# Moving a recurrence and two of four complex rotations from VectorE to GpSimd in a decoder's S5 and latent-attention stage

## The chip, the cores and the metric

The kernel runs on 1 core of one Trainium2 chip. The metric is the device time of one execution in microseconds (us), from its start to its end.

## The reference, cut to what matters

One inference step of a two-layer decoder, for a prompt of 256 tokens and 32 sample tokens (8 requests of 4). Layer 0 has two kinds of attention and a PEER mixer (experts chosen per token). Layer 1, where the change lies, has an S5 state space beside a latent attention (MLA) over cached pages, then an output projection and a second PEER mixer:

```python
# S5: 512 channels in 32 groups, one complex state of 64 per group (2048 states)
s[t] = abar * s[t-1] + bu[t]          # complex; 256 steps for the prompt, 4 for each request
y = Re(C s) + D u ; z = gelu(y) ; out_c = z * sigmoid(z @ w_glu + b_glu)
# MLA of the samples: 8 heads over 1024 cached positions (8 pages of 128) and the new tokens
p = softmax(mask((q_nope . k_nope + q_pe . k_pe) * scale)) ; out_d = p @ v
x = x + concat(out_c, out_d) @ w_out ; x = x + peer(rms_norm(x))
```

## The kernel before

All engines' programs are written by hand, with semaphores between them; each engine runs its own list of instructions strictly in order, and a wait holds up whatever stands behind it on that engine. The DMA queues of SP, ScalarE (ACT) and GpSimd (POOL) are fed from the same lists.

**The prompt's scan.** The 2048 complex states are cut into four quarters g = 0..3, each a pair (re, im) of tiles of 128 partitions x 1024 (4 blocks of 256 steps). TensorE makes the inputs `BU[g]` (`states_in(g)`, 16 matmuls, copied out by ACT). A complex scan is turned into two real ones: VectorE (DVE) rotates the inputs into a turning frame (`states_turn(g)`, L2311: `cmul` with the table `E`, 6 operations of 128x1024 over the tiles `s5_turns`, `s5_states`, `s5_tmp`, `s5_turned`), scans 8 blocks (`states_scan(g)`, L2315, L2318), and turns back (`states_turn_back(g)`, L2322, four operations of 128x1024 and two small ones), then raises `quarter_ready`. TensorE multiplies by C (`states_out(g)`), DVE adds D u (`out_of_states(g)`, L2350) and raises `y_ready`.

**The samples' recurrence.** `sample_states` (L2334) on DVE: 4 steps over 8 requests; each step has two complex halves of three operations and two adds, all of 128x128. It raises `samples_ready`, for which `sample_states_out` on TensorE waits.

**The latent attention of the samples** runs in two rounds r = 0, 1 of four requests. `latent_scores(r)` on TensorE (L1285) needs the transposed latents `CKPT` and rotary keys `KPP0`; DVE turns them into `S_SD` and raises `sd_scores` (`latent_scores` L2373); ACT takes the exponential; TensorE transposes it (`latent_turn`), ACT copies; TensorE multiplies by the values `CKPV` (`latent_values`, L1317); DVE scales (`latent_out`).

**Pages.** `pages_of` (L438, L439) issues 8 DMAs for one request, one a page. Round 0: SP loads requests 0 and 1, POOL 2 and 3. Round 1's latents: after `quarter_ready` 2, SP loads request 4 and half of 7 (12 DMAs), POOL 6 and the other half of 7 (12), ACT 5 (8). The values of request 3 are loaded by POOL after `sd_scores` 1, and those of requests 5 and 6 by SP.

The orders that matter, written out by hand:

- DVE: `absorbed_queries`, `sample_states`, `latent_scores(0)`, sample output, turn 0, scan 0, back 0, turn 1, `latent_out(0)`, output 0, scan 1, back 1, turned output, turn 2, output 1, scan 2, back 2, `latent_scores(1)`, turn 3, scan 3, `latent_out(1)`, output 2, back 3, output 3.
- TensorE: `states_in(2)`, `latent_scores(0)`, `sample_states_out`, `latent_turn(0)`, `latent_values(0)`, `states_out(0)`, `states_in(3)`, `states_out(1)`, `latent_scores(1)`, `latent_turn(1)`, `latent_values(1)`, `states_out(2)`, `states_out(3)`, the GLU, the output projection.

In the tables below L1700 is the helper `TT` (a two-input DVE operation, after which DVE waits for its end), L1706 `STT`, L709 the helper `mm` of TensorE, L1391 ACT's copy from PSUM, L2389 the last reduction of `latent_scores` on DVE, L648 and L653 two subtractions that POOL does in the PEER part.

Of the kernel before, what the change touches and what calls it, by code (L numbers as in the profile page):

```python
# [13 lines left out]
ALU = mybir.AluOpType  # L14
# [5 lines left out]
P = 128  # L20
# [118 lines left out]
def build(nc, I, O, stop=4):  # L139
    ctx = ExitStack()  # L140
    with ctx:
# [301 lines left out]
        def _(sp):  # L443
# [14 lines left out]
            for c in range(4):  # L458
                load(W_IN0[:, 2 * c:2 * c + 2, 0:512], I["ev_w_in"][:, 2 * c:2 * c + 2, 0:512], f"w_in0_piece{c}")
# [50 lines left out]
            if live(2):  # L510
                load(W_QS[0][0], I["peer_w_q"][0, :, :, 0:512], "w_q_loaded0")

            def peer_loads(l):

                sp.wait_ge(sem("x_updated"), 2 * l + 1)
                for n in range(4):
                    if n >= 1:
                        load(W_QS[l][n], I["peer_w_q"][l, :, :, 512 * n:512 * n + 512], f"w_q_loaded{n}")
                    if n % 2 == 0:
                        load(KEYS2[n // 2], I["peer_k"][l, :, PH * (n // 2):PH * (n // 2) + PH, :], f"keys_loaded{n // 2}")  # L520
# [31 lines left out]
            if live(3):  # L552
# [50 lines left out]
                pages_of(sp, CKPT[7][:, 0:4], I["pool_ckv"][:, :, 0:P], 7, "latents_loaded1", 0, 4)  # L603
# [8 lines left out]
            if live(4):  # L612

                sp.wait_ge(sem("oc_ready"), 4)
                sp.wait_ge(sem("pages_used"), 4)
                load(W_QS[1][0], I["peer_w_q"][1, :, :, 0:512], "w_q_loaded0")
                peer_loads(1)
# [11 lines left out]
        def _(pool):  # L629
# [12 lines left out]
            v_rows = I["peer_v"].rearrange("l a b d -> (l a b) d")  # L642

# [47 lines left out]
        def _(pe):  # L691
# [126 lines left out]
            def peer(l):  # L818
# [12 lines left out]
                for m in range(2 * PH):  # L831
                    if m % 4 == 0:
                        pe.wait_ge(sem(f"w_q_loaded{m // 4}"), 16 * (l + 1))
# [181 lines left out]
            for t, n in IN_ORDER:  # L1015
# [5 lines left out]
                for c in range(KC):  # L1021
                    if n == 0 and c % 2 == 0:
                        pe.wait_ge(sem(f"w_in0_piece{c // 2}"), 16)
                    ins = pe.matmul(bank[:, :], HT[:, c, t * P:t * P + P], W_IN0[:, c, 512 * n:512 * n + 512], start=(c == 0), stop=(c == KC - 1))  # L1024
# [144 lines left out]
            def odd():  # L1169
# [95 lines left out]
                states_in(2)  # L1265
# [72 lines left out]
                latent_scores(0)  # L1338
                sample_states_out()
# [35 lines left out]
        def _(act):  # L1375
# [71 lines left out]
            def peer(l):  # L1447
# [124 lines left out]
            def odd():  # L1572
# [73 lines left out]
                pages_of(act, CKPT[5], I["pool_ckv"][:, :, 0:P], 5, "latents_loaded1")  # L1646
# [25 lines left out]
        def _(dve):  # L1672
# [535 lines left out]
            def odd():  # L2208
# [125 lines left out]
                def sample_states():  # L2334
                    dve.wait_ge(sem("bu_ready"), 4)
                    ab = [bc(par[11], 2, DEC_B), bc(par[12], 2, DEC_B)]
                    prev = [S0[:, k] for k in range(2)]
                    for n in range(DEC_T):
                        now = [BUS[:, k, :, n:NS:DEC_T] for k in range(2)]
                        tm = [STMP[:, k] for k in range(4)]  # L2340
                        cmul([tm[0], tm[1]], ab, prev, [tm[2], tm[3]])
                        for k in range(2):
                            TT(now[k], now[k], tm[k], ALU.add)
                        prev = now
                    for k in range(2):
                        step(dve.tensor_copy(LASTS[:, k], BUS[:, k, :, DEC_T - 1:NS:DEC_T]))
                    settle()
                    say("samples_ready")

# [78 lines left out]
                states_turn(3)  # L2428
# [188 lines left out]
```

## Time and profile before

| | |
|---|---|
| median of 3 runs | 2369.81 us (2369.67 to 2374.76) |
| the profiled execution's own time | 2364.29 us |
| its span, first to last instruction | 2362.6 us |
| busy: TensorE, DVE, ACT, GpSimd | 2023.3, 1199.5, 651.1, 982.2 us |
| mean granted TensorE clock | 0.932 |

The span is what the trace shows; the rest of the profiled execution's time lies around it. Busy time is a mean over stages with different limits, so a stage is read by its own rows: by which instruction waits for which, and what ended last.

### The profile page before, as it was taken

The page shows a single profiled execution, that of the slowest core. Times are in us where ns is not written, and L with a number is a line of the kernel's source. Part 1 is how long each engine was busy: PE and PEld are TensorE (multiplying, and loading weights), DVE is VectorE, ACT ScalarE, POOL GpSimd, SP SyncE. Part 2 cuts the span into 40 slices and gives each one's busy share as a digit, 9 for nine tenths or more (in the row PEclk, how much of TensorE's full clock was granted, in tenths as well). Part 3 has the DMA queues.
Part 4 walks back from the last instruction along what each step waited for, and adds up shares of the span by engine and source line. Part 5 has one row for each costly group of instructions (what it writes and reads, how often), then busy time and mean ns, then how long its engine had stood idle before and what let it go on. Part 6 is the DMA issues. An engine that isn't in the chain of part 4 may idle for free.

```text
span 2362.6 us, 38222 instructions
## 1 busy us (share of the span) xinstructions
PE 2023.3 (86%) x14225; PEld 1485.4 (63%) x14225; DVE 1199.5 (51%) x3489; ACT 651.1 (28%) x977; POOL 982.2 (42%) x832
## 2 busy tenths in 40 slices
PE   9887999999998668889798468999999986777777
PEld 4554799999997333333356236999999983323332
DVE  2553499633333433578456953998133343333333
ACT  1331245555552000112124012454555530000000
POOL 0011368850003666666511301678600026666665
PEclk9899999999999788999998689999999998889888
DMA  6454424445556999999942234244445469999998
GB/s 233 186 202 172 152 82 160 158 163 162 169 162 226 342 361 391 358 338 353 342 142 57 81 126 152 64 154 159 162 162 169 162 196 357 353 357 359 368 361 319
DMA packets 176794, 529.89 MB, mean 224 GB/s; under 512 B 22018, under 2 KB 49187, under 8 KB 176099
## 3 DMA queue, kind: packets, MB, share of 16 engines
q0 software_dynamic: 86912, 309.64, 36.0%
q1 hardware_dynamic: 88546, 217.30, 27.4%
q8 instruction: 114, 1.87, 0.3%
q14 instruction: 70, 0.57, 0.1%
q10 hardware_dynamic: 1152, 0.52, 0.1%
HBM read 524.69 MB, written 2.69 MB: 223 GB/s over the span
## 4 chain that ended last, share of the span: by engine, by line
PE 67%; DVE 9%; POOL 7%; issue 5%; another core or an unknown queue 5%; DMA 4%; ACT 2%; SPq 0%; DVEq 0%; POOLq 0%; ACTq 0%
PE bank L882 10%; PE bank L884 10%; PE bank L883 10%; PE bank L709 9%; PE bank L946 9%; PE bank L922 4%; POOL u_low L653 3%; POOL v_slot L662 3%; PE bank L964 3%; DMA v_slot<-in_peer_v,v_rows 3%; PE bank L1024 2%; DVE i_one_hot L2004 2%; PE bank L911 1%; PE bank L941 1%
## 5 line engine op out<-in xcount | busy, mean ns | idle before, releaser
L662 POOL DMA_INDIRECT v_slot<-in_peer_v,v_rows x417 | 395.9, 949 | 691.9 <-PE bank L884 441.1
L882 PE MATMUL bank<-h_parts,u_high 128*128 128x288 f32 x2048 | 607.2, 296 | 7.4 <-POOL u_low L653 5.8
L883 PE MATMUL bank<-h_parts,u_high 128*128 128x288 f32 x2048 | 604.4, 295 | 0.0
L884 PE MATMUL bank<-h_parts,u_low 128*128 128x288 f32 x2048 | 602.8, 294 | 0.0
L882 PEld LDWEIGHTS bank<-h_parts,u_high 128*128 128x128 f32 x2048 | 384.1, 188 | 11.4 <-POOL u_low L653 9.4
L884 PEld LDWEIGHTS bank<-h_parts,u_low 128*128 128x128 f32 x2048 | 385.7, 188 | 0.0
L883 PEld LDWEIGHTS bank<-h_parts,u_high 128*128 128x128 f32 x2048 | 384.6, 188 | 0.0
L1452 ACT CAST u_high<-u_slot 128x1024 fp32r<-128x1024 f32 x256 | 269.2, 1052 | 399.5 <-PE bank L884 240.9
L653 POOL TENSOR_TENSOR u_low<-u_slot,u_high 128x1024 fp32r<-128x1024 f32 x120 | 320.4, 2680 | 94.1 <-ACT u_high L1452 93.8
L946 PE MATMUL bank<-v_slot,weight_columns 128*32 128x512 f32 x1412 | 276.9, 688 | 54.3 <-DMA v_slot<-in_peer_v,v_rows 35.0
L1984 DVE TENSOR_TENSOR u_low<-u_slot,u_high 128x1024 fp32r<-128x1024 f32 x136 | 166.7, 1226 | 274.6 <-ACT u_high L1452 274.6
L946 PE MATMUL bank<-v_slot_of_columns,weight_columns 128*32 128x512 f32 x636 | 242.6, 668 | 63.9 <-DVE weight_columns L2011 52.5
L1997 DVE TENSOR_SCALAR i_one_hot<-bank,keep 128x512 f32<-128x512 f32 x144 | 108.0, 751 | 316.9 <-remote 199.7
L2004 DVE SCALAR_TENSOR_TENSOR i_one_hot<-keep,i_pairs,bank 128x128 f32<-128x128 f32 x576 | 165.5, 344 | 134.6 <-PE bank L922 63.1
L922 PE MATMUL bank<-hidden_rows,i_one_hot 128*128 128x128 f32 x1152 | 173.4, 294 | 24.2 <-DVE i_one_hot L1997 13.1
L922 PEld LDWEIGHTS bank<-hidden_rows,i_one_hot 128*128 128x128 f32 x1152 | 153.2, 203 | 52.5 <-issue 30.7
L1482 ACT ACTIVATE hidden_rows<-bank 128x288 f32<-128x288 f32 x256 | 181.3, 708 | 10.4 <-PE bank L884 10.3
L662 POOL DMA_INDIRECT v_slot_of_columns<-in_peer_v,v_rows x159 | 151.3, 952 | 65.9 <-issue 45.4
L946 PEld LDWEIGHTS bank<-v_slot,weight_columns 128*32 128x32 f32 x1412 | 53.5, 118 | 157.7 <-issue 154.4
L648 POOL TENSOR_TENSOR w_q_low<-w_q,w_q_high 128x1024 fp32r<-128x1024 f32 x24 | 57.2, 2393 | 195.5 <-ACT w_q_high L1462 195.5
L946 PEld LDWEIGHTS bank<-v_slot_of_columns,weight_columns 128*32 128x32 f32 x636 | 41.6, 115 | 138.5 <-issue 75.2
L1548 ACT ACTIVATE key_squared<-bank 128x512 f32<-128x512 f32 x64 | 38.3, 599 | 304.8 <-PE bank L964 251.3
(371 smaller groups left out, 2420.7 us busy)
## 6 DMA issues: line engine op xcount, KB each, us to landing
u_slot<-in_peer_ut SPq DMA_DIRECT2D x256, 512.0 KB, 3.5
w_q<-in_peer_w_q SPq DMA_DIRECT2D x8, 2048.0 KB, 16.9
region<-in_cache_a_kt SPq DMA_DIRECT2D x8, 960.0 KB, 11.0
region<-in_cache_a_v SPq DMA_DIRECT2D x8, 960.0 KB, 12.4
v_slot<-in_peer_v,v_rows POOLq DMA_INDIRECT x417
region<-in_ev_w_in SPq DMA_DIRECT2D x3, 2048.0 KB, 15.7
region<-in_pool_kv POOLq DMA_DIRECT2D x32, 128.0 KB, 3.2
region<-in_pool_kv SPq DMA_DIRECT2D x32, 128.0 KB, 3.1
```

The lines of the kernel that those rows point to most:

```text
L653: pool.tensor_tensor(ULOW[e % 4], US[e % 4], UHIGH[high_slot(e)].bitcast(F32), ALU.subtract).then_inc(sem("u_split_by_pool"), 1)
L662: pool.indirect_dma_start(out=VS[l][slot], out_offset=None, in_=v_rows, in_offset=bass.IndirectOffsetOnAxis(ap=IDX[:, at:at + 1], axis=0)) ...
L709: ins = pe.matmul(out, lhsT, rhs, start=(n == 0), stop=(n == len(pairs) - 1))
L882: pe.matmul(bank, uh, HR[:, 0, c, :], start=(c == 0), stop=False)
L883: pe.matmul(bank, uh, HR[:, 1, c, :], start=False, stop=False)
L884: ins = pe.matmul(bank, ul, HR[:, 0, c, :], start=False, stop=(c == KC - 1))
L922: ins = pe.matmul(out, OH1[:, q % 2, i, :], HID[:, :, hidden_column(t), :], start=True, stop=True)
L946: ins = pe.matmul(banks[6 - 2 * kind + h][32 * i:32 * i + 32, :], WZ[:, 4 * (q % 4) + i, 31 - j:63 - j], slots[i][:, 512 * h:512 * h + 512 ...
L1452: act.copy(UHIGH[high_slot(e)], US[e % 4]).then_inc(sem("u_high"), 1)
L1482: act.activation(HID[:, e // ROWS, :, e % ROWS], banks[4 + e % 4][:, 0:NT], ACT.Gelu_apprx_tanh).then_inc(sem("gelu_done"), 1)
L1984: dve.tensor_tensor(ULOW[e % 4], US[e % 4], UHIGH[high_slot(e)].bitcast(F32), ALU.subtract).then_inc(sem("u_split_by_dve"), 1)
L2004: step(dve.scalar_tensor_tensor(out=OH1[:, q % 2, i, :], in0=iota, scalar=I2T[:, t:t + 1], in1=banks[2 + q % 2][:, i * P:i * P + P], op0=A ...
```

## The change

1. `sample_states` leaves DVE and is written out on POOL, behind POOL's round-0 latents: 34 operations of 128x128 (the same 4 steps; sums in another order), with a wait for the engine's own results three times a step.
2. The turns of quarters 1 and 3 (`states_turn`) leave DVE and become `quarter_turn(1)` and `quarter_turn(3)` on POOL, 6 operations of 128x1024 each, in three pairs with a wait behind each pair. `quarter_turn(1)` stands behind `sample_states` and ahead of POOL's loads of the values of request 3; `quarter_turn(3)` stands at the end of POOL's part, behind a wait for `y_ready` 3. DVE waits for `turns_by_pool` 1 ahead of scan 1 and for `turns_by_pool` 2 ahead of scan 3.
3. DVE's order: turn 0 goes ahead of the sample output; scan 1 goes ahead of `latent_out(0)` and output 0.
4. TensorE's order: `latent_scores(0)` goes ahead of `states_in(2)`. ACT's order stays.
5. Round 1's latents behind `quarter_ready` 2: POOL's 12 DMAs are shared out, so SP has 16 (requests 4 and 7) and ACT 16 (5 and 6).
6. Two sets of four semaphores are merged into one (names and counts only).

```diff
@@ GpSimd
+            def quarter_turn(g):
+                pool.wait_ge(sem("bu_ready"), 8 * (g + 1) + 4 * (g // 2))
+                cos, sin = (E[g // 2][:, k, 4 * (g % 2):4 * (g % 2) + 4, :] for k in range(2))
+                re, im = BU[g][:, 0], BU[g][:, 1]
+                out = XR2[g % 2]
+                pool_step(pool.tensor_tensor(out[1], cos, im, ALU.mult))
+                pool_step(pool.tensor_tensor(out[0], cos, re, ALU.mult))
+                pool_settle()
+                pool_step(pool.tensor_tensor(im, sin, im, ALU.mult))
+                pool_step(pool.tensor_tensor(re, sin, re, ALU.mult))
+                pool_settle()
+                pool_step(pool.tensor_tensor(out[0], out[0], im, ALU.add))
+                pool_step(pool.tensor_tensor(out[1], out[1], re, ALU.subtract))
+                pool_settle()
+                pool.nop().then_inc(sem("turns_by_pool"), 1)
+
+            def pool_step(ins):
+                nstep[0] += 1
+                ins.then_inc(sem("pool_step"), 1)
+            def pool_settle():
+                pool.wait_ge(sem("pool_step"), nstep[0])
+
+            def sample_states():
+                pool.wait_ge(sem("s5_factors_made"), 3)
+                pool.wait_ge(sem("tbls_then_odd_small_loaded"), 48 + 16 * 16)
+                pool.wait_ge(sem("bu_ready"), 20)
+                by = [bc(S5P[:, 11], 2, DEC_B), bc(S5P[:, 12], 2, DEC_B)]
+                prev = [S0[:, k] for k in range(2)]
+                for n in range(DEC_T):
+                    now = [BUS[:, k, :, n:NS:DEC_T] for k in range(2)]
+                    tm = [STMP[:, k] for k in range(4)]
+                    pool_step(pool.tensor_tensor(tm[0], by[0], prev[0], ALU.mult))
+                    pool_step(pool.tensor_tensor(tm[1], by[0], prev[1], ALU.mult))
+                    pool_step(pool.tensor_tensor(tm[2], by[1], prev[1], ALU.mult))
+                    pool_step(pool.tensor_tensor(tm[3], by[1], prev[0], ALU.mult))
+                    pool_settle()
+                    pool_step(pool.tensor_tensor(now[0], now[0], tm[0], ALU.add))
+                    pool_step(pool.tensor_tensor(now[1], now[1], tm[1], ALU.add))
+                    pool_settle()
+                    pool_step(pool.tensor_tensor(now[0], now[0], tm[2], ALU.subtract))
+                    pool_step(pool.tensor_tensor(now[1], now[1], tm[3], ALU.add))
+                    pool_settle()
+                    prev = now
+                for k in range(2):
+                    pool_step(pool.tensor_copy(LASTS[:, k], BUS[:, k, :, DEC_T - 1:NS:DEC_T]))
+                pool_settle()
+                pool.nop().then_inc(sem("samples_ready"), 1)
...
                 for b in (2, 3):
                     pages_of(pool, CKPT[b], I["pool_ckv"][:, :, 0:P], b, "latents_loaded_by_pool0")
+                sample_states()
+                quarter_turn(1)
 
                 pool.wait_ge(sem("sd_scores"), 1)
                 pages_of(pool, CKPV[3], I["pool_ckv"][:, :, P:2 * P], 3, "values_loaded_by_pool0")
...
-                pool.wait_ge(sem("quarter_ready"), 2)
-                pages_of(pool, CKPT[6], I["pool_ckv"][:, :, 0:P], 6, "latents_loaded_by_pool1")
-                pages_of(pool, CKPT[7][:, 4:8], I["pool_ckv"][:, :, 0:P], 7, "latents_loaded_by_pool1", 4, 4)
+                pool.wait_ge(sem("y_ready"), 3)
+                quarter_turn(3)
@@ SP
-                pages_of(sp, CKPT[7][:, 0:4], I["pool_ckv"][:, :, 0:P], 7, "latents_loaded1", 0, 4)
+                pages_of(sp, CKPT[7], I["pool_ckv"][:, :, 0:P], 7, "latents_loaded1")
@@ TensorE
-                states_in(2)
...
                 latent_scores(0)
+                states_in(2)
                 sample_states_out()
@@ ACT
-                pages_of(act, CKPT[5], I["pool_ckv"][:, :, 0:P], 5, "latents_loaded1")
+                for b in (5, 6):
+                    pages_of(act, CKPT[b], I["pool_ckv"][:, :, 0:P], b, "latents_loaded1")
@@ DVE
                 absorbed_queries()
-                sample_states()
                 dve.wait_ge(sem("ot1_prompt"), 2)
                 dve.wait_ge(sem("tbl0_then_tbldn_loaded"), 32)
                 latent_scores(0)
+                states_turn(0)
                 out_of_sample_states()
-                states_turn(0)
                 states_scan(0)
                 states_turn_back(0)
-                states_turn(1)
+                dve.wait_ge(sem("turns_by_pool"), 1)
+                states_scan(1)
                 latent_out(0)
                 out_of_states(0)
-                states_scan(1)
                 states_turn_back(1)
...
                 latent_scores(1)
-                states_turn(3)
+                dve.wait_ge(sem("turns_by_pool"), 2)
                 states_scan(3)
```

## Rows read from the trace of the kernel before

**Rows 1.** The page: the chain that ended last, share of the span by engine.

```profile
PE 67%; DVE 9%; POOL 7%; issue 5%; another core or an unknown queue 5%; DMA 4%; ACT 2%; SPq 0%; DVEq 0%; POOLq 0%; ACTq 0%
```

**Rows 2.** Busy time by stretch: length, then PE, PEld, DVE, ACT, POOL, PEclk, DMA.

```profile
1303.00:1347.00 44.00, 19.77 (x207) 12.42 (x208) 41.02 (x59) 5.69 (x13) 16.61 (x32) 0.58 0.25 66
```

**Rows 3.** The chain that ended last, in order of time: start, length, what.

```profile
1360.07 2.09 DMA ckv_t_pages<-in_pool_ckv
...
1363.25 5.69 PE bank L1297 x32
...
1376.82 4.34 PE bank L1326 x72
1381.45 4.58 PE bank L709 x32
1386.06 0.49 DVE s_out L1706
```

**Rows 4.** DVE's instructions in order of time: start, length, operation.

```profile
1290.26 0.62 DVE L1700 TENSOR_TENSOR s_sample_tmp<-s_par,s_state 128x128 f32<-128x128 f32 x2 [0.24 <-DVE ring L2369]
...
1303.36 1.52 DVE L1700 TENSOR_TENSOR mla_sample_scores<-key_scale,bank 128x512 f32<-128x512 f32 x2 [0.25 <-DVE s_last_sample L2346]
...
1309.29 1.10 DVE L1706 SCALAR_TENSOR_TENSOR s_out<-s_in,s_skip,bank 128x32 f32<-128x32 f32 x4
1310.63 2.48 DVE L1700 TENSOR_TENSOR s_tmp<-s_turns,s_states 128x1024 f32<-128x1024 f32 x2 [0.25 <-DVE s_out L1706]
...
1318.19 4.77 DVE L2318 TENSOR_TENSOR_SCAN s_tmp<-s_par,s_turned 128x256 f32<-128x256 f32 x8
...
1346.66 0.16 DVE L2330 TENSOR_TENSOR s_last_prompt<-s_states 128x4 f32<-128x4 f32 x1
...
1372.17 0.15 DVE L1703 TENSOR_SCALAR region<-region 128x1 f32<-128x1 f32 x1
```

**Rows 5.** DVE groups by shape, 1288 to 1393 us: busy time, mean ns of one.

```profile
L1700 DVE TENSOR_TENSOR s_sample_tmp<-s_par,s_sample_states 128x128 f32<-128x128 f32 x12 | 4.6, 387 | 0.4
...
L1700 DVE TENSOR_TENSOR s_sample_tmp<-s_sample_tmp 128x128 f32<-128x128 f32 x8 | 2.3, 292 | 0.3
```

**Rows 6.** TensorE's and ACT's instructions, by start.

```profile
1320.79 3.64 PE L1326 MATMUL bank<-ckv_pages,mla_sample_probs_t 128*32 128x128 f32 x64 [8.05 <-DMA ckv_pages<-in_pool_ckv]
...
1334.99 3.56 PE L1231 MATMUL bank<-s_in,s_b_t 32*128 32x256 f32 x16
...
1290.87 0.59 ACT L1391 COPY out_t<-bank 128x512 f32<-128x512 f32 x1 [0.18 <-ACT out_t L1391]
```

**Rows 7.** Page loads on the queues of POOL, SP and ACT, by start.

```profile
1281.64 0.54 POOL L439 DMA_DIRECT2D ckv_t_pages<-in_pool_ckv  x1 [0.61 <-issue]
...
1310.41 0.54 POOL L439 DMA_DIRECT2D ckv_pages<-in_pool_ckv  x1 [28.24 <-issue]
...
1346.38 0.54 POOL L439 DMA_DIRECT2D ckv_pages<-in_pool_ckv  x1 [0.62 <-issue]
...
1261.28 17.23 SPq L439 DMA_DIRECT2D ckv_t_pages<-in_pool_ckv  x16
...
1347.86 7.74 ACTq L439 DMA_DIRECT2D ckv_t_pages<-in_pool_ckv  x8
```

**Rows 8.** POOL's two-input operations, alone and in the PEER part.

```profile
1457.27 9.30 POOL L648 TENSOR_TENSOR w_q_low<-w_q,w_q_high 128x1024 fp32r<-128x1024 f32 x4 [95.77 <-ACT w_q_high L1462]
...
1584.97 4.46 POOL L653 TENSOR_TENSOR u_low<-u_slot,u_high 128x1024 fp32r<-128x1024 f32 x1
```

**Rows 9.** DVE beside POOL's operations; in the first row DVE had begun first.

```profile
386.77 2.29 DVE L1700 TENSOR_TENSOR top_equal<-sel_ab_f,keep 128x2048 f32<-128x2048 f32 x1
...
1582.78 4.39 DVE L1700 TENSOR_TENSOR top_equal<-top_equal,top_index 128x2048 f32<-128x2048 f32 x1
...
1603.07 2.40 DVE L1949 CAST top_index<-region 128x256 f32<-128x256 uint32 x1
1605.38 2.42 DVE L1950 TENSOR_SCALAR sel_ab<-region 128x128 uint32<-128x128 uint32 x1
```

More of the change, by code:

```diff
@@ L458, in _ @@
             for c in range(4):
-                load(W_IN0[:, 2 * c:2 * c + 2, 0:512], I["ev_w_in"][:, 2 * c:2 * c + 2, 0:512], f"w_in0_piece{c}")
+                load(W_IN0[:, 2 * c:2 * c + 2, 0:512], I["ev_w_in"][:, 2 * c:2 * c + 2, 0:512], f"w_in0_piece_then_w_q_loaded{c}")
             load(iota, I["iota"], "const_then_w_uq_loaded")
@@ L510, in _ @@
             if live(2):
-                load(W_QS[0][0], I["peer_w_q"][0, :, :, 0:512], "w_q_loaded0")
+                load(W_QS[0][0], I["peer_w_q"][0, :, :, 0:512], "w_in0_piece_then_w_q_loaded0")
             def peer_loads(l):
@@ L517, in peer_loads @@
                     if n >= 1:
-                        load(W_QS[l][n], I["peer_w_q"][l, :, :, 512 * n:512 * n + 512], f"w_q_loaded{n}")
+                        load(W_QS[l][n], I["peer_w_q"][l, :, :, 512 * n:512 * n + 512], f"w_in0_piece_then_w_q_loaded{n}")
                     if n % 2 == 0:
@@ L615, in _ @@
                 sp.wait_ge(sem("pages_used"), 4)
-                load(W_QS[1][0], I["peer_w_q"][1, :, :, 0:512], "w_q_loaded0")
+                load(W_QS[1][0], I["peer_w_q"][1, :, :, 0:512], "w_in0_piece_then_w_q_loaded0")
                 peer_loads(1)
@@ L642, in _ @@
             v_rows = I["peer_v"].rearrange("l a b d -> (l a b) d")
+            nstep = [0]
+            def quarter_turn(g):
[13 more added lines that the diff above has]
+                pool.nop().then_inc(sem("turns_by_pool"), 1)
@@ L832, in peer @@
                     if m % 4 == 0:
-                        pe.wait_ge(sem(f"w_q_loaded{m // 4}"), 16 * (l + 1))
+                        pe.wait_ge(sem(f"w_in0_piece_then_w_q_loaded{m // 4}"), 16 * (l + 2))
                     if m == 4:
@@ L1022, in _ @@
                     if n == 0 and c % 2 == 0:
-                        pe.wait_ge(sem(f"w_in0_piece{c // 2}"), 16)
+                        pe.wait_ge(sem(f"w_in0_piece_then_w_q_loaded{c // 2}"), 16)
                     ins = pe.matmul(bank[:, :], HT[:, c, t * P:t * P + P], W_IN0[:, c, 512 * n:512 * n + 512], start=(c == 0), stop=(c == KC - 1))
@@ L1287, in latent_scores @@
                         pe.wait_ge(sem("qabs_ready"), 1)
-                    pe.wait_ge(sem(f"latents_loaded{r}"), 16 * (4 * PAGES + 4 * r))
-                    pe.wait_ge(sem(f"latents_loaded_by_pool{r}"), 16 * (4 * PAGES - 4 * r))
+                    pe.wait_ge(sem(f"latents_loaded{r}"), 16 * (4 + 2 * r) * PAGES)
+                    pe.wait_ge(sem(f"latents_loaded_by_pool{r}"), 16 * (4 - 2 * r) * PAGES)
                     for lat in (True, False):
@@ L1460, in w_q_high @@
                     if m % 4 == 0:
-                        act.wait_ge(sem(f"w_q_loaded{m // 4}"), 16 * (l + 1))
+                        act.wait_ge(sem(f"w_in0_piece_then_w_q_loaded{m // 4}"), 16 * (l + 2))
                     act.copy(W_QHIGH[m % 4], W_QS[l][m // 4][:, :, m % 4 * P:m % 4 * P + P]).then_inc(sem("w_q_high"), 1)
@@ L2332, in states_turn_back @@
                     say("quarter_ready")
[L2334 to L2348, printed above, removed]
                 def out_of_states(g):
```

## The prediction, made before the changed kernel was run

> **What bounds the kernel now.** I read the page first. Over the whole span TensorE carries the chain that ended last (PE 67%) and DVE 9% of it [rows 1]; most of it is the PEER part, which the change leaves alone. The change touches one stage, about 1282 to 1409 us, so I read that stage alone: its busy time, the chain, then each engine in order of time. Times without a unit are us from the span's start. Between 1303 and 1347 DVE is busy 41.0 of 44.0 us and TensorE 19.8, at a mean granted clock of 0.58 [rows 2]. So DVE sets the first half, and work taken off it looks like a gain there.
>
> The chain says something else of the second half. It goes through a page's DMA at 1360.07, then TensorE's scores of round 1 at 1363.25 (L1297), and only then DVE; `sd_scores` 2 is raised at 1372.3 [rows 3, 4], behind the last step of DVE's scores at 1372.17. From there: the values at 1376.82 (L1326), `states_out(2)` at 1381.45 (L709), and DVE's output 2 at 1386.06 [rows 3], 13.7 us after `sd_scores` 2. Turn 3 and scan 3 lie beside that: 7.56 + 4.8 = 12.4 us from 1372.4, done at 1384.8, ahead of 1386.06. So the end of the stage follows `sd_scores` 2, and I ask only when that comes; behind it I keep 13.7 us and all that follows.
>
> **What is removed.** From DVE the recurrence, 1290.26 to 1303.1, 12.8 us, and turn 1, which is like turn 0 from 1310.63 to 1318.19, 7.56 us [rows 4], both ahead of the point where `sd_scores` 2 is set. Turn 3, another 7.56, is worth nothing, since it ends beside the 13.7 us above; its price afterwards is what counts. The semaphore names cost nothing (no instruction is added). If all else stood still, the first half would gain 20.4.
>
> **What POOL pays.** A 128x1024 subtraction takes POOL 9.30/4 = 2.33 us [rows 8], DVE's takes 1.24 (2.48 for two) [rows 4]. A turn on POOL is 6 x 2.33 = 14.0. Its 128x128 operations the trace does not show. Lower bound: the size's share, 2.33/8 = 0.29. Upper bound: DVE's own small operations, 0.29 (packed) and 0.39 (with stride) [rows 5], times 2.33/1.24 = 1.9, so 0.55 and 0.73; with 6 packed and 28 strided ones 23.7 us. Between 34 x 0.29 = 9.9 and 23.7 I take the middle, 17 (0.5 each), plus 13 waits for its own results, put at 0.1 each by choice: 18.3. POOL is free for it at 1282.2 [rows 7], so `samples_ready` would come at 1300.5. [...]
>
> **What DVE pays while POOL works.** This is the term that decides. In the PEER part both engines run two-input operations at once. DVE's 128x2048 operation takes 2.29 when it is first, and 4.39 when a POOL operation is under way; POOL's, 2.33 alone, takes 4.46 [rows 8, 9]. They alternate: each runs whole while the other waits, and each POOL operation costs DVE 4.39 - 2.29 = 2.1. That DVE does not wait for its results between two operations does not help: a cast at 1603.07 and the operation started behind it at 1605.38 take 2.40 and 2.42, each held up by one POOL operation [rows 9]. A turn on POOL laid beside DVE's turns, scans and back turns, all of two SBUF inputs, so costs DVE 6 x 2.1 = 12.6 us, where it saves 7.56. Bounds: 0 (no such wait with these tiles) and 6 x 2.33 = 14.0. I take 12.6, the nearest row by far: same engines, same kinds. For the scan no row shows it; a product, a cast and a scalar operation were all held up, so I take the scan as held up too, and price the other case as a rival. DVE's score operations read one input from PSUM; I let them run free, a choice. The Trainium skill (SBUF — State Buffer, Who interferes with whom) says that a VectorE instruction with two SBUF inputs and a GpSimd instruction that reads SBUF exclude each other for the whole instruction. By that rule, with which rows 8 and 9 agree, the scan is held up and the score operations are not.
>
> **First half.** `latent_scores(0)` on DVE can begin when ACT has copied the prompt's output, 1290.87 + 0.59 and its signal, so 1291.7 [rows 6]. With all of TensorE's products there DVE took 5.8 for it, 1303.36 to 1309.15, just ahead of the sample output at 1309.29; waiting for TensorE, in round 1, it was 9.1 behind TensorE's start at 1363.25 [rows 3, 4]. I take 7.0: `sd_scores` 1 at 1298.7, 10.4 earlier. DVE starts turn 0. POOL has some 4 small operations left; they alternate with 4 of DVE's 6, about 1.5 a pair: `samples_ready` 1304.7. Turn 1 starts; two more pairs at 3.3 end turn 0 at 1311.3. The sample output (one input in PSUM) 1.3: 1312.6. Scan 0 meets the 3.5 POOL operations that are left, 4.8 + 3.5 x 2.1 = 12.2: 1324.8. Back 0 takes 5.0: `quarter_ready` 1 at 1329.9, before at 1328.0 (1310.63 + 7.56 + 4.8 + 5.0). POOL ends turn 1 near 1323 (6 x 2.33, plus its own waits, 4). Scan 1 follows at once, to 1334.7.
>
> Behind turn 1 stands POOL's load of the values of request 3. Before, it started at 1310.41 and the values' matmuls waited for it until 1320.79, 10.4 later [rows 6, 7]. Now 1323 + 10.4 = 1333.4; values 4.5, then `states_out(0)` about 6 (7.0 before, up to 1334.99; `states_out(2)` took 4.6) [rows 3, 6]: 1344. DVE waits for it some 8 us behind scan 1, then output 0 (0.7) and back 1 (5.0): `quarter_ready` 2 at 1349.9. Before it was 1346.9 [rows 4]. The account: 10.4 and 7.6 gained; 12.4 lost to POOL's operations (1.0 small ones, 4.1 in turn 0, 7.4 in scan 0), 8.6 to the late values: 3 us later. TensorE's reordering costs nothing: `states_in(2)` (as much as `states_in(3)`, 3.56 [rows 6]) and its copies now stand ahead of the exponential on ACT, which puts that off by some 4 us, far from 1333.
>
> **Second half.** Turned output 0.6, turn 2 7.6, output 1 0.7: scan 2 could start at 1358.8. POOL needs 36.5 from its first load of values to its last (32 issues, 1310.41 to 1346.92) [rows 7]: 1323 + 36.5 = 1359.6, just when `y_ready` 3 has come. So its turn 3 falls wholly on scan 2 and back 2: 9.8 + 12.6 = 22.4, `quarter_ready` 3 at 1381.2. The latents: 16 issues on SP take 17.2 where 12 take three quarters of that, 12.9, ACT's 16 about 15.5 (8 took 7.74) [rows 7], landing 2 later: 1349.9 + 0.8 + 17.3 + 2 = 1370, TensorE's scores by 1376. They are there before DVE; that edit is hidden, and would cost up to 4.3 if DVE were early. DVE's scores 5.9: `sd_scores` 2 at 1387.1, before 1372.3: 14.8 later. Scan 3 finds turn 3 done.
>
> **The sum.** The profiled execution took 2364.29, its span 2362.6; 2364.3 + 14.8 = 2379.1 there. The median shown is 5.5 above it, 2369.81, and the forecast goes by it: 2384.6.
>
> **The rivals.**
> *Cheap or dear small operations.* Same mechanism, other bound. At 0.29 the recurrence ends at 1293, turn 1 starts under the scores and blocks only about 3.4 operations; `quarter_ready` 2 at about 1337.7, but turn 3 still blocks scan 2 and back 2: 2.7 later than before, 2372.5. At the upper bound `samples_ready` slips to about 1316 and all behind by as much: 24 later, 2394.
> *The scan isn't held up.* Then a POOL operation or two pass under each scan: 9 later, 2379.
> *The two engines don't disturb each other.* For it: no row shows these tiles. Against: every overlap in rows 9. Then `quarter_ready` 2 comes at 1342.2, limited by request 3's values, not by DVE; the latents land at 1362.3, TensorE needs 9.1 (1363.25 to 1372.3): 1371.3, 1 earlier, 2368.8, no change.
> *Faster.* One mechanism: POOL's turn 1 is over before DVE's turn 0 has begun, because small operations cost 0.29 or less and nothing is held up; the values of request 3 land by 1317, `quarter_ready` 2 at 1333.7, `sd_scores` 2 at 1362.8: 9.5 earlier, 2360.3. It decides from turn 1 ending by about 1310 together with a turn 3 that delays scan 2 and back 2 by under 5.
>
> **Chances and range.** Held up as above 0.70 (own range 2372.5 to 2394), scan free 0.12, no disturbance 0.10, faster 0.08. What the measurement can tell from no change is about 0.2%, 4.7 us. Slower: 0.64 of the first, 0.10 of the second: 0.74. Same 0.15, faster 0.11 (a little of the third goes each way). The range reaches to the undisturbed case and to near the upper bound: 2368 to 2393.
>
> **What the profile after would show.** POOL's 128x128 operations at 0.3 to 0.7 us, `samples_ready` near 1305. POOL's 128x1024 operations 3.3 long in place of 2.33 beside DVE, and DVE's 1.24 grown to 3.3, its scans from 0.6 to 2.7. The values' matmuls (L1326) near 1333, with DVE idle ahead of output 0. POOL's turn 3 upon scan 2 and back 2, `quarter_ready` 3 near 1381, `sd_scores` 2 near 1387, 13.7 us from there to output 2. The forecast is wrong if DVE's operations keep 1.24 beside POOL's, or if POOL's turn 3 falls where DVE reads PSUM or is idle.

## The result, and the profile after

The change made the kernel slower: 2387.81 us (median of 16 executions, 2377.28 to 2396.95) against 2374.16 us for the kernel before in the same job (16 executions). The ratio of the runs is 1.0064, with a 95% interval of 1.0048 to 1.008 (the two medians divided give 1.0057). The forecast was 2384.6 over 2369.81, a ratio of 1.0062. The profiled execution after took 2392.0 us, its span 2390.3 us, at a mean granted clock of 0.925 (before 2364.29, 2362.6 and 0.932).

The two spans differ by 27.7 us, and most of that arose ahead of the changed stage. A landmark shows it: DVE's copy of the absorbed queries, which starts the stage in both kernels. Before, it starts at 1289.59 us; after, at 1305.64, so 16 us of the difference arose before the changed stage began. Another profiled execution of the kernel before, taken later, has the same copy 11.7 us later than the first, with the same code (DVE's list in time; start, length, engine, line, operation):

```profile
1301.26 0.42 DVE L2369 COPY ring<-bank 128x256 f32<-128x256 f32 x1 [0.76 <-PE bank L1260]
```

And after:

```profile
1305.64 0.42 DVE L2407 COPY ring<-bank 128x256 f32<-128x256 f32 x1 [0.72 <-PE bank L1313]
```

So the stage is measured from that copy (its start is called S) to the first matmul of the output projection. It took 119.9 us before and 130.8 after, 10.9 longer. All landmarks below are us behind S, one profiled execution for each kernel. "Scan 2" is its length; "PE scores 2" is the start of TensorE's scores of round 1; "values" are the starts of the values' matmuls of rounds 0 and 1.

| kernel | S | stage | `sd_scores` 1, 2 | `quarter_ready` 1 to 4 | scan 2 | PE scores 2 | values | output 2 |
|---|---|---|---|---|---|---|---|---|
| before | 1289.6 | 119.9 | 19.6, 82.7 | 38.3 57.2 76.0 102.1 | 4.8 | 73.7 | 31.2, 87.2 | 96.5 |
| before_again | 1301.3 | 120.7 | 19.5, 83.2 | 38.3 57.2 76.0 102.9 | 4.8 | 73.7 | 31.0, 88.0 | 97.2 |
| after | 1305.6 | 130.8 | 9.6, 93.1 | 39.1 55.8 87.0 112.8 | 17.4 | 75.4 | 38.9, 98.0 | 107.2 |
| after_again | 1306.5 | 132.5 | 9.6, 93.6 | 39.5 55.9 87.5 113.2 | 17.7 | 75.4 | 39.3, 98.4 | 107.5 |
| turn3_on_dve | 1309.7 | 122.5 | 9.6, 84.2 | 39.6 55.9 74.6 103.4 | 4.8 | 75.4 | 39.3, 89.0 | 97.7 |
| values3_by_act | 1307.8 | 129.8 | 9.6, 89.3 | 39.1 51.9 83.2 110.6 | 17.5 | 71.3 | 23.2, 94.1 | 105.0 |
| orders_and_pages_only | 1309.0 | 124.0 | 19.5, 86.3 | 38.3 57.2 76.2 106.0 | 4.8 | 76.6 | 31.0, 91.2 | 100.4 |
| sample_only_old_pages | 1305.3 | 113.5 | 9.6, 76.4 | 28.3 47.3 65.9 95.7 | 4.8 | 67.2 | 21.4, 80.8 | 90.0 |
| pool_reads | 1298.0 | 128.3 | 8.1, 90.7 | 38.5 52.8 84.6 110.4 | 15.9 | 72.4 | 38.2, 95.5 | 104.8 |
| pool_writes | 1309.9 | 122.5 | 9.7, 84.2 | 39.6 55.9 74.6 103.4 | 4.8 | 75.5 | 39.4, 89.0 | 97.7 |
| sample_only | 1293.3 | 117.2 | 9.6, 80.0 | 28.4 47.3 66.0 99.4 | 4.8 | 70.9 | 21.4, 84.5 | 93.7 |
| sample_only_spread | 1300.4 | 110.7 | 9.6, 73.2 | 28.4 47.3 66.0 92.9 | 4.8 | 63.7 | 21.4, 78.0 | 87.2 |

**The two collisions.** POOL's list in time after, which answers to [rows 7, 8]: the recurrence, turn 1, the load of request 3's values, the last of POOL's loads and turn 3.

```profile
1297.28 0.42 POOL L679 TENSOR_TENSOR s_sample_tmp<-s_par,s_state 128x128 f32<-128x128 f32 x1
...
1312.87 0.76 POOL L692 COPY s_last_sample<-s_sample_states 128x128 f32<-128x128 f32 x2
1313.82 2.35 POOL L652 TENSOR_TENSOR s_turned_b<-s_turns,s_states 128x1024 f32<-128x1024 f32 x1 [0.18 <-POOL s_last_sample L692]
1316.12 3.33 POOL L653 TENSOR_TENSOR s_turned_b<-s_turns,s_states 128x1024 f32<-128x1024 f32 x1
...
1329.26 3.32 POOL L659 TENSOR_TENSOR s_turned_b<-s_turned_b,s_states 128x1024 f32<-128x1024 f32 x1
1333.92 0.58 POOL L439 DMA_DIRECT2D ckv_pages<-in_pool_ckv  x1 [1.34 <-issue]
...
1370.16 0.54 POOL L439 DMA_DIRECT2D ckv_pages<-in_pool_ckv  x1 [0.61 <-issue]
1370.71 2.47 POOL L652 TENSOR_TENSOR s_turned_b<-s_turns,s_states 128x1024 f32<-128x1024 f32 x1
...
1383.88 2.73 POOL L659 TENSOR_TENSOR s_turned_b<-s_turned_b,s_states 128x1024 f32<-128x1024 f32 x1
```

DVE's list in the same stretches, which answers to [rows 4]; a bracket is the idle time ahead of the row and what ended it.

```profile
1315.10 0.15 DVE L1757 TENSOR_SCALAR region<-region 128x1 f32<-128x1 f32 x1
1315.40 5.14 DVE L1754 TENSOR_TENSOR s_tmp<-s_turns,s_states 128x1024 f32<-128x1024 f32 x2
1320.57 3.25 DVE L1754 TENSOR_TENSOR s_turned<-s_tmp,s_tmp 128x1024 f32<-128x1024 f32 x1
1323.86 6.52 DVE L1754 TENSOR_TENSOR s_tmp<-s_turns,s_states 128x1024 f32<-128x1024 f32 x2
1330.42 3.24 DVE L1754 TENSOR_TENSOR s_turned<-s_tmp,s_tmp 128x1024 f32<-128x1024 f32 x1
...
1335.04 4.77 DVE L2372 TENSOR_TENSOR_SCAN s_tmp<-s_par,s_turned 128x256 f32<-128x256 f32 x8 [0.24 <-DVE s_out L1760]
...
1344.89 4.77 DVE L2372 TENSOR_TENSOR_SCAN s_tmp<-s_par,s_turned_b 128x256 f32<-128x256 f32 x8
...
1355.76 0.48 DVE L1760 SCALAR_TENSOR_TENSOR s_out<-s_in,s_skip,bank 128x256 f32<-128x256 f32 x1 [5.52 <-PE bank L762]
...
1370.35 17.38 DVE L2372 TENSOR_TENSOR_SCAN s_tmp<-s_par,s_turned 128x256 f32<-128x256 f32 x8 [0.24 <-DVE s_out L1760]
...
1392.83 1.52 DVE L1754 TENSOR_TENSOR mla_sample_scores<-key_scale,bank 128x512 f32<-128x512 f32 x2
...
1398.61 0.15 DVE L1757 TENSOR_SCALAR region<-region 128x1 f32<-128x1 f32 x1
```

Lay the two lists side by side. POOL's turn 1 (1313.82 to 1332.58) runs beside DVE's turn 0 (1315.40 to 1333.66): a DVE operation of 1.24 us in [rows 4] is 3.25 long, POOL's of 2.35 is 3.3 long, and each turn takes over 18 us. POOL's turn 3 begins 0.36 us behind the start of DVE's scan 2, and the eight scans take 17.38 us in place of 4.77.

**What follows from the first collision.** Request 3's values leave POOL only behind turn 1, and TensorE, here in time, has been ready for 23 us (before 8.05 us, [rows 6]):

```profile
1344.53 3.64 PE L1378 MATMUL bank<-ckv_pages,mla_sample_probs_t 128*32 128x128 f32 x64 [23.03 <-DMA ckv_pages<-in_pool_ckv]
...
1381.03 3.38 PE L1349 MATMUL bank<-ckv_t_pages,ring 128*32 128x512 f32 x16 [12.34 <-DMA ckv_t_pages<-in_pool_ckv]
```

DVE then idles 5.52 us ahead of output 0. The second row is TensorE's scores of round 1, which start 11.8 us before DVE takes them up at 1392.83: the late latents are hidden, where before they set `sd_scores` 2 [rows 3].

**The chain that ended last** (start, length, what), which answers to [rows 3]:

```profile
1342.31 2.13 DMA ckv_pages<-in_pool_ckv
1344.53 4.34 PE bank L1378 x72
1349.16 6.57 PE bank L762 x32
...
1370.35 17.39 DVE s_tmp L2372 x8
...
1403.61 4.34 PE bank L1378 x72
1408.24 4.58 PE bank L762 x32
```

The round-1 latents have left the chain; the values of request 3 and scan 2 have come in. DVE's share of a stretch tells nothing of it. Below is the stretch that answers to [rows 2] (length, then PE, PEld, DVE, ACT, POOL, PEclk, DMA): DVE is "busy" 35.4 of 42 us, though 10.7 of the 18.3 us of turn 0, most of which lies in this stretch, are waits inside its instructions.

```profile
1319.00:1361.00 42.00, 16.70 (x130) 10.03 (x130) 35.43 (x38) 4.68 (x13) 25.69 (x29) 0.58 0.20 55
```

### The profile page after: what moved, and what is told of

Its sections match the earlier page's. It is cut to its first block, busy times and chain, and to the rows that moved or that the text cites. A ratio compares the mean times of both kernels' runs of the same rounds, so it can differ in the third digit from the quotient of the medians.

```text
span 2390.3 us, 38227 instructions
## 1 busy us (share of the span) xinstructions
PE 2032.2 (85%) x14225; PEld 1489.4 (62%) x14225; DVE 1196.2 (50%) x3443; ACT 651.0 (27%) x977; POOL 1025.2 (43%) x866
## 4 chain that ended last, share of the span: by engine, by line
PE 58%; POOL 15%; another core or an unknown queue 8%; issue 7%; DVE 5%; DMA 4%; ACT 2%; SPq 1%; POOLq 1%; DVEq 0%; ACTq 0%
PE bank L935 10%; PE bank L937 10%; PE bank L936 10%; PE bank L762 9%; POOL v_slot L714 6%; POOL v_slot_of_columns L714 4%; PE bank L999 3%; POOL u_low L705 3%; PE bank L1017 3%; PE bank L1077 2%; PE bank L975 2%; DMA v_slot<-in_peer_v,v_rows 2%; DVE s_tmp L2372 1%; PE bank L1026 1%
## 5 line engine op out<-in xcount | busy, mean ns | idle before, releaser
L999 PE MATMUL bank<-v_slot,weight_columns 128*32 128x512 f32 x1412 | 285.2, 705 | 60.6 <-DMA v_slot<-in_peer_v,v_rows 37.5
L999 PE MATMUL bank<-v_slot_of_columns,weight_columns 128*32 128x512 f32 x636 | 236.1, 659 | 66.9 <-DVE weight_columns L2065 50.3
L1535 ACT ACTIVATE hidden_rows<-bank 128x288 f32<-128x288 f32 x256 | 181.3, 708 | 10.4 <-PE bank L937 10.3
L1601 ACT ACTIVATE key_squared<-bank 128x512 f32<-128x512 f32 x64 | 38.3, 598 | 314.7 <-issue 138.5
## 6 DMA issues: line engine op xcount, KB each, us to landing
w_q<-in_peer_w_q SPq DMA_DIRECT2D x8, 2048.0 KB, 17.5
region<-in_cache_a_v SPq DMA_DIRECT2D x8, 960.0 KB, 11.8
```

What stands on the lines that cost most here:

```text
L999: ins = pe.matmul(banks[6 - 2 * kind + h][32 * i:32 * i + 32, :], WZ[:, 4 * (q % 4) + i, 31 - j:63 - j], slots[i][:, 512 * h:512 * h + 512 ...
L1535: act.activation(HID[:, e // ROWS, :, e % ROWS], banks[4 + e % 4][:, 0:NT], ACT.Gelu_apprx_tanh).then_inc(sem("gelu_done"), 1)
```

## The experiments

### One collision each: turn3_on_dve and values3_by_act

`turn3_on_dve` gives the second rotation back to DVE; `values3_by_act` takes the values of request 3 out of POOL's queue from behind turn 1.

```diff
@@ turn3_on_dve
-                pool.wait_ge(sem("y_ready"), 3)
-                quarter_turn(3)
...
-                dve.wait_ge(sem("turns_by_pool"), 2)
+                states_turn(3)
@@ values3_by_act
-                pages_of(pool, CKPV[3], I["pool_ckv"][:, :, P:2 * P], 3, "values_loaded_by_pool0")
...
+                act.wait_ge(sem("pages_loaded"), 16)
                 latent_exp(0)
+                pages_of(act, CKPV[3], I["pool_ckv"][:, :, P:2 * P], 3, "values_loaded_by_pool0")
```

> The changed kernel with the turn of quarter 3 back on DVE; the recurrence and turn 1 stay on GpSimd, pages as changed. I read the stage's length from DVE's copy of the absorbed queries to the first matmul of the output projection: 119.9 us in the profile before, 130.8 after. Theory (GpSimd's turn 3 holds up scan 2 and back 2 by 12.6 us, and DVE's own turn 3 costs nothing): scan 2 takes 4.8 again in place of 17.4; round 1's scores are then bounded by the latents' DMAs, 19.6 behind quarter_ready 2, so the stage is about 121.7, some 9 us less than after, ratio to before about 1.001. Rival (the loss lies in the late values of request 3 and in the pages' new split): the stage stays at 128 or more, ratio 1.004 or more.

Measured: 2387.46 us against 2383.49 before, ratio 1.0006 (0.999 to 1.0021); stage 122.5. DVE's list shows scan 2 at its old length, and a new wait behind it, for TensorE's scores, which start at 75.4 because the latents of round 1 come late:

```profile
1374.54 4.77 DVE L2370 TENSOR_TENSOR_SCAN s_tmp<-s_par,s_turned 128x256 f32<-128x256 f32 x8 [0.24 <-DVE s_out L1758]
...
1387.07 0.69 DVE L1752 TENSOR_TENSOR mla_sample_scores<-key_scale,bank 128x512 f32<-128x512 f32 x1 [2.83 <-PE bank L1347]
```

So turn 3 on POOL costs 130.8 - 122.5 = 8.3 us of the stage, not the whole 12.6: `quarter_ready` 3 is 12.4 earlier without it, but `sd_scores` 2 only 8.9, since DVE then waits for TensorE's scores.

> The changed kernel with the values of request 3 loaded from ACT's queue behind the exponential, in place of GpSimd's queue behind its turn 1. Theory (the load queued behind GpSimd's turn 1 makes DVE wait 5.5 us ahead of output 0): the values' matmuls start about 14 us earlier, DVE no longer waits, quarter_ready 2 comes 5.2 us earlier (50.6 behind the copy of the absorbed queries, 55.8 in the profile after), turn 3 on GpSimd still meets scan 2, so the stage is about 125.6 long against 130.8. Rival (turn 3's start is set by GpSimd's queue or the wait is hidden anyway): 130 or more.

Measured: 2394.32 us against 2383.49, ratio 1.004 (1.0022 to 1.0058). `quarter_ready` 2 came 3.9 us earlier and `sd_scores` 2 3.8 us earlier, less than the 5.5 us of DVE's wait, since DVE still waits 1.62 us ahead of output 0: with the values done early, `states_out(0)` starts as soon as `quarter_ready` 1 lets it (1346.97), and took 6.98 us. The stage ended only 1.0 us earlier (129.8), where 125.6 was expected. By the stage alone the rival (130 or more) would stand; that `quarter_ready` 2 moved decides against it. The other 2.8 us were given back behind `sd_scores` 2. Two windows around that tail, of this kernel,

```profile
1395.00:1408.00 13.00, 7.88 (x85) 5.83 (x86) 6.98 (x14) 4.75 (x8) 0.00 (x0) 0.50 0.01 2
1408.00:1421.00 13.00, 7.48 (x38) 3.31 (x38) 5.64 (x8) 0.44 (x1) 0.00 (x0) 0.76 0.07 17
```

and of the kernel after, around the same work (the stretches are cut a little differently, so the counts differ):

```profile
1396.00:1410.00 14.00, 8.16 (x94) 6.11 (x95) 7.46 (x17) 4.76 (x8) 0.00 (x0) 0.57 0.01 2
1410.00:1423.00 13.00, 7.47 (x47) 3.66 (x46) 5.65 (x8) 0.45 (x1) 0.00 (x0) 0.87 0.22 72
```

PEclk, the third figure from the end, is 0.50 and 0.76 here, 0.57 and 0.87 there. The level of 1.2 GHz (0.50) held through the values and into `states_out(2)`: its first 12 of 32 128x256 matmuls ran at that level, 0.63 us each in place of 0.38. `states_out(2)` took 6.2 us in place of 4.6 and `states_out(3)` 7.0 in place of 6.0, together 2.6 of the 2.8 us. TensorE does the same work in both; why the level rose later here the rows don't say. The value queue is a cause of the late `quarter_ready` 2, as expected; what taking the values out of it saves in time is a fifth of what was expected (1.0 us against 5.2), and most of the rest went to the clock.

### The edits around the moved work: orders_and_pages_only

All arithmetic goes back to DVE (the recurrence as before, all four turns); the new orders, the new semaphores and the new split of the pages stay.

```diff
@@ POOL
-                sample_states()
-                quarter_turn(1)
...
-                quarter_turn(3)
@@ DVE
                 absorbed_queries()
+                sample_states()
...
-                dve.wait_ge(sem("turns_by_pool"), 1)
+                states_turn(1)
...
-                dve.wait_ge(sem("turns_by_pool"), 2)
+                states_turn(3)
```

> No arithmetic on GpSimd: recurrence and all four turns on DVE, with the changed orders of TensorE and DVE and the changed split of the pages. Theory (TensorE's order is hidden, and the split puts 4 more page DMAs on SP where the chain of before goes through them): round 1's scores start 19.6 behind quarter_ready 2 in place of 16.4, the stage is about 123.1 against 119.9 of before, ratio about 1.0014. Rival (orders and split cost nothing, the whole loss is GpSimd's): 119.9, ratio 1.000. Third (the split helps, since GpSimd's DMAs are gone): under 119.

Measured: 2387.41 us against 2383.49, ratio 1.0018 (1.0 to 1.0035); stage 124.0, 4.1 us longer than before. `quarter_ready` 2 stands where it stood, and TensorE's scores of round 1 start 19.4 us behind it, where the kernel before needed 16.5. The chain shows what they wait for: the last of SP's 16 latents (before 12).

```profile
1383.80 1.76 DMA ckv_t_pages<-in_pool_ckv
1385.60 6.32 PE bank L1345 x32
```

So the chain points at the split of the pages (the new orders came with it here; `sample_only` against `sample_only_old_pages` below has the split alone). In the kernel after it is hidden behind scan 2.

### What holds DVE up: pool_reads and pool_writes

Turn 3 is on DVE here as well. At its old place POOL gets other work: in `pool_reads` six 128x1024 products of the table `E`, in `pool_writes` fourteen 128x1024 fills with zeros, both in pairs with a wait behind each pair and into a tile that DVE's turn 3 overwrites, so that what is computed is unchanged.

```diff
@@ pool_reads
                 pool.wait_ge(sem("y_ready"), 3)
-                quarter_turn(3)
+                for n in range(6):
+                    pool_step(pool.tensor_tensor(XR2[1][n % 2], E[1][:, 0, 4:8, :], E[1][:, 1, 4:8, :], ALU.mult))
...
@@ pool_writes
-                quarter_turn(3)
+                for n in range(14):
+                    pool_step(pool.memset(XR2[1][n % 2], 0.0))
...
@@ DVE, both
                 dve.wait_ge(sem("turns_by_pool"), 2)
+                states_turn(3)
```

> Turn 3 is back on DVE; in its old place GpSimd multiplies the two turning tables six times into a scratch tile (128x1024, two SBUF inputs; the products are thrown away, DVE writes the tile again afterwards). Theory (what costs is GpSimd reading SBUF beside DVE's scan, whatever the data): scan 2 takes 17.4 us as in the profile after, sd_scores 2 comes 93 behind the copy of the absorbed queries, and DVE's own turn 3 behind it costs nothing: stage 130.8. Rival (the loss came from DVE waiting for the result of GpSimd's turn 3, or from its data): scan 2 at 4.8, stage near 122.5.

Measured: 2390.45 us against 2378.03 before, ratio 1.0056 (1.0037 to 1.0075). First POOL's row, then DVE's:

```profile
1362.48 15.41 POOL L739 TENSOR_TENSOR s_turned_b<-s_turns 128x1024 f32<-128x1024 f32 x6
```

```profile
1359.84 15.92 DVE L2377 TENSOR_TENSOR_SCAN s_tmp<-s_par,s_turned 128x256 f32<-128x256 f32 x8 [0.24 <-DVE s_out L1765]
1375.79 3.18 DVE L2383 TENSOR_TENSOR s_turned<-s_turns,s_tmp 128x1024 f32<-128x1024 f32 x1
1378.90 1.21 DVE L2384 SCALAR_TENSOR_TENSOR s_turned<-s_turns,s_tmp 128x1024 f32<-128x1024 f32 x1
```

Six products with nothing to do with DVE's data hold it up by 15.92 - 4.77 = 11.2 us in the scan and 3.18 - 1.22 = 2.0 in the first operation behind it: 13.1 in all, 2.2 for each POOL operation. The stage of 128.3 is 2.5 us under the 130.8 of after, because scan 2 began 2.9 us earlier in it. That has nothing to do with the products: the code ahead of scan 2 is that of the kernel after. The values' matmuls started 0.7 us earlier and took 0.2 less, and `states_out(0)` took 4.58 us at a granted clock of 1.00, where it took 6.57 at 0.68 after. So the first half of the stage can differ by 2.9 us between two executions whose code is the same up to there.

> As pool_reads, but GpSimd writes zeros into the scratch tile 14 times (128x1024, no input), so that it is busy about as long. Theory (the two engines exclude each other only where GpSimd reads SBUF and DVE has two SBUF inputs): DVE's scan 2 keeps 4.8 us, sd_scores 2 at 84.2, stage 122.5. Rival (any GpSimd operation on SBUF holds DVE up): scan 2 grows by the time of up to eight of GpSimd's writes, 8 to 13 us, stage 130 or more.

Measured: 2378.64 us against 2378.03, ratio 1.0009 (0.9989 to 1.0029); stage 122.5, as `turn3_on_dve`. POOL, then DVE:

```profile
1375.46 13.28 POOL L739 MEMSET s_turned_b<- 128x1024 f32 x14
```

```profile
1374.74 4.77 DVE L2377 TENSOR_TENSOR_SCAN s_tmp<-s_par,s_turned 128x256 f32<-128x256 f32 x8 [0.24 <-DVE s_out L1765]
1379.55 1.23 DVE L2383 TENSOR_TENSOR s_turned<-s_turns,s_tmp 128x1024 f32<-128x1024 f32 x1
```

POOL is busy nearly as long, over the same scan and back turn, and DVE loses nothing. So POOL's being busy is not the cause, nor its writes, nor the semaphores; its reading of SBUF is. The Trainium skill (SBUF — State Buffer, Who interferes with whom) says that a VectorE instruction with two SBUF inputs contends with a GpSimd instruction that reads SBUF and not with one that only writes it; with both halves these two runs agree.

### Where GpSimd does help: sample_only_old_pages, sample_only, sample_only_spread

All three keep the recurrence on POOL and the new orders, and have all four turns on DVE. They differ in the pages: `sample_only` keeps the new split, `sample_only_old_pages` has that of the kernel before, `sample_only_spread` has it too and moves the values of request 6 from SP, where they stood ahead of the latents of requests 4 and 7, to ACT.

```diff
@@ sample_only
                 sample_states()
-                quarter_turn(1)
...
-                quarter_turn(3)
@@ sample_only_spread, besides: SP
-                sp.wait_ge(sem("pages_used"), 4)
-                pages_of(sp, CKPV[6], I["pool_ckv"][:, :, P:2 * P], 6, "values_loaded1")
-
                 sp.wait_ge(sem("quarter_ready"), 2)
...
@@ ACT
+                act.wait_ge(sem("pages_used"), 4)
+                pages_of(act, CKPV[6], I["pool_ckv"][:, :, P:2 * P], 6, "values_loaded1")
```

> Only the samples' recurrence on GpSimd, where it meets nothing that reads two SBUF inputs on DVE; all four turns on DVE, pages split as before, TensorE's scores first. Theory: sd_scores 1 comes 10 us earlier than before (9.5 behind the copy of the absorbed queries), quarter_ready 2 at 47 in place of 57.2, then SP's queue bounds: it ends its value pages near 51, so the latents land near 66 and sd_scores 2 comes near 75 in place of 82.7; the stage is about 112.4 long, ratio to before about 0.997. Rival (any arithmetic on GpSimd beside DVE costs what it saves): 119 or more.

Measured: 2379.05 us against 2383.49, ratio 0.998 (0.9961 to 0.9999); stage 113.5. The stage is 6.4 us shorter than before, and from `quarter_ready` 2 to TensorE's scores it takes 19.9 us, not 16.5: SP still issues values when the latents could go.

> Only the samples' recurrence on GpSimd, all four turns on DVE, with the changed orders and the changed split of the pages. Theory: quarter_ready 2 near 47 behind the copy of the absorbed queries; SP's 16 latents' DMAs start near 51 and land near 70.4, sd_scores 2 at 79.5, stage 117. So turn 1 on GpSimd costs about 5 us (turn3_on_dve: 122.5) and the split 3.5 (sample_only_old_pages: 113.5). Rival (turn 1 on GpSimd is free or gains): 122 or more here.

Measured: 2372.68 us against 2378.03, ratio 0.9987 (0.9972 to 1.0003); stage 117.2, `sd_scores` 2 at 80.0. With the runs above this gives the whole account of the stage: 119.9, orders and pages +4.1 (124.0), recurrence to POOL -6.8 (117.2), turn 1 to POOL +5.3 (122.5), turn 3 to POOL +8.3 (130.8). The new split alone, against `sample_only_old_pages`, is 3.7. Each step is the difference of two single profiles, so it is good to some 1 to 3 us, and it holds for the order in which the parts are put in. The ratios of the whole time, each good to about 0.0016 (4 us), go the same way: recurrence 7.4 us gained (1.0018 to 0.9987), turn 1 4.5 lost (to 1.0006), turn 3 6 or 14 lost (to 1.0032 or 1.0064). The gain of `sample_only` over the kernel before is too small for its own ratio to show.

> sample_only_old_pages with the values of request 6 loaded from ACT's queue behind request 5's latents, in place of SP's queue ahead of requests 4 and 7. Theory (SP's queue, not DVE, now sets when round 1's latents land): they land near 62.5 in place of 67, DVE reaches its scores near 66, sd_scores 2 at 72.3 in place of 76.4, stage 109.5, ratio to before about 0.9957. Rival (bound by DVE or by the DMAs' transfer itself): 113 or more.

Measured: 2366.95 us against 2378.03, ratio 0.9945 (0.9925 to 0.9965); stage 110.7, 9.2 us shorter than before. It beats the kernel before, and with it the kernel after, which is slower than the kernel before. SP's queue goes straight to the latents; then TensorE's row:

```profile
1348.47 12.44 SPq L439 DMA_DIRECT2D ckv_t_pages<-in_pool_ckv  x12
```

```profile
1364.03 3.64 PE L1346 MATMUL bank<-ckv_t_pages,ring 128*32 128x512 f32 x16 [9.71 <-DMA ckv_t_pages<-in_pool_ckv]
```

TensorE still waits 9.71 us for these latents. With the 9.1 us from there to the end of DVE's scores [rows 3, 4] they give 63.7 + 9.1 = 72.8, and back 2 with 5.9 behind it gives 66.0 + 5.9 = 71.9; `sd_scores` 2 came at 73.2. So latents and DVE are within a microsecond of each other here.

### The scatter: after_again and before_again

Both kernels unchanged, timed once more in one job, to see whether the 16 us ahead of the stage belong to the change.

> The changed kernel once more, with a new profile. Its first profile puts 10.9 us of loss into the stage (119.9 to 130.8), the ratio 1.0064 is 15.2 us. Theory (what is beyond 10.9 is scatter of the parts that the change does not touch): the stage is 130 to 131 again and the ratio comes nearer to 1.0046. Rival (a part ahead of the stage is slower too, by the changed semaphores or code): the ratio stays at 1.006 or more while the stage is the same.

Measured: 2393.53 us against 2384.03, ratio 1.0032 (1.0018 to 1.0046); stage 132.5, beyond the 130 to 131 expected. Most of the 1.7 us more than in the first profile came at the end: from output 2 to output 3 it took 13.3 us in place of 11.8, at a granted clock of 0.72 in place of 0.86 from 110 to 122 us behind S.

> The kernel before once more, against itself, with a new profile. Expected: ratio 1.000, interval about 0.002 to either side, stage 119.9 within 1 us; how far the part ahead of the stage (1289.6 us in the first profile) moves between two profiles says how much of the difference of two whole spans is scatter.

Measured: 2387.7 us against 2384.03, ratio 1.0011 (0.9994 to 1.0029), for one and the same code; stage 120.7, S at 1301.3. So S moves by 11.7 us with nothing changed (`pool_reads` and `pool_writes`, one code up to turn 3, have it 11.9 apart), and the two ratios of the changed kernel, 1.0064 and 1.0032, have intervals that don't quite meet. The stage differs by 10.9 us in one pair of profiles and by 11.8 in the other, 0.46% and 0.50% of the time; that lies between the two ratios. The first ratio's excess over the stage is taken as scatter of the parts ahead of it; what makes the parts ahead scatter stays open.

## Why the prediction was right, step by step

Times after are shifted here by 16.05 us, the difference of the two S.

- **The end follows `sd_scores` 2 with 13.7 us behind it.** Right: 14.1 us after (107.2 - 93.1), and the stage lengthened by 10.9 where `sd_scores` 2 moved by 10.4. In `values3_by_act`, where TensorE stayed longer at 1.2 GHz, the 13.7 became 15.7.
- **`sd_scores` 1 at 1298.7.** Right: 1299.2.
- **Recurrence 18.3 us, `samples_ready` 1304.7.** Mis-sized, by 7.1 us: it came at 1297.6. The length was 16.4 us (1297.28 to 1313.63), with operations of 0.40 to 0.53 us, the waits for its own results lying in the gaps between them; it started 1.0 earlier than taken; and it ended before DVE's turn 0 began, so the 4.2 us of alternating small operations did not happen. The packed operations took 0.40 to 0.42, those with a stride 0.45 to 0.53. The Trainium skill (GPSIMD Engine Reference, Elementwise — side-by-side cycle accounting) gives 2.6 cycles an element for a two-input operation on GpSimd, at that page's 1.2 GHz an estimate of 0.28 us for 128 elements; the trace is 0.12 us or more above it.
- **Each POOL operation costs DVE 2.1 us, 12.6 a turn, the scan included.** Right, and the term that decides. Scan 2 took 17.38, and 4.77 + 12.6 = 17.4. Turn 0 grew from 7.56 to 18.3, by 10.7: POOL's first operation had begun 1.6 us ahead of it. The rivals "the scan isn't held up" and "the engines don't disturb each other" fell, and `pool_reads` beside `pool_writes` shows the cause.
- **Turn 1 holds up turn 0 by 4.1 and scan 0 by 7.4.** The place was wrong: turn 1 started 6.9 us earlier than taken (1297.8) and lay on turn 0 almost alone; scans 0 and 1 kept 4.77. `quarter_ready` 1 came at 1328.7 (forecast 1329.9).
- **Request 3's values at 1333.4, DVE's wait 8.6, `quarter_ready` 2 at 1349.9.** The mechanism was right, the size off by 4.5: 1328.5, 5.5 and 1345.4, since turn 1 was over 6.5 earlier and the way from there to the values was 1.5 longer. `values3_by_act` shows the wait to be real (3.9 us), and smaller than it looks. With this the first half came out on the other side: `quarter_ready` 2, forecast 3 us later than before, was 1.4 us earlier (55.8 against 57.2), so the whole loss of the stage arose behind it.
- **Turn 3 falls wholly on scan 2 and back 2.** Right in time and price: from `quarter_ready` 2 to 3 forecast 31.3 us, measured 31.2. All of it fell on the scan.
- **The split of the pages is hidden, and would cost up to 4.3 if DVE were early.** Right: TensorE's scores were done long before DVE's, and the split costs 3.7 where DVE is early.
- **The sum, +14.8.** Too large: `sd_scores` 2 was 10.4 later. The missing 4.4 are the 4.5 us of the first half: the 7.1 of `samples_ready`, less what came back on the way to the values. The median was 13.6 us over its partner, and the ratio, 1.0064, met the forecast's 1.0062; but the second pair of medians is 9.5 apart, its ratio 1.0032, and the stage lengthened by 10.9 and 11.8. That the ratio fits so closely is luck: what arose ahead of the stage, taken here as scatter, made up for a sum that was too large.

## What to carry to other kernels

Before moving elementwise work from VectorE to GpSimd, ask what VectorE will be doing at that time: beside two-input SBUF work the transfer cost 2.1 us of VectorE for each 128x1024 operation, more than the 1.24 us that it saved; the recurrence on the same engine, laid beside VectorE's waits, its reads of PSUM and a few small operations, gained 6.8 us. Ask, too, what stands behind the moved work in that engine's queue. And read what the stage's end waits for: with the recurrence moved, 2.8 us more (113.5 to 110.7) came from the order of one queue's page loads.

## What the runs showed of the hardware beyond what was expected

- `TENSOR_TENSOR_SCAN` is held up as the 128x1024 operations of turn 0 are. Eight of them, queued without waits between, still let six POOL operations in: each of these, 128x1024, added 2.1 to 2.2 us.
- Fills with zeros on POOL took 13.28/14 = 0.95 us for 128x1024, and did not slow VectorE: the eight scans kept 4.77 us, the 128x1024 operation behind them 1.23.
- A chain that was 3.8 us earlier lost 2.8 of them again in the stretch that follows (`values3_by_act`), 2.6 of these in matmuls that ran longer at 1.2 GHz, with the same work.
- The same 32 matmuls of `states_out(0)` took 4.58 us or 6.57 in two executions of the same code up to there, by the granted clock (1.00 or 0.68). A step of 2 us, read from one profile each, need not be the edit's.
- Two profiled executions of the same code differed by 11.7 us ahead of the stage. A difference of that size between two spans has to be placed before it is explained.
